# Norms of a second transformer block, scaled, turned and modulated by token halves with GpSimd taking the first half

## The chip, the cores and the metric

The kernel runs on one core of a Trainium2 chip. The metric is device microseconds (us) of one execution, as the median of several runs. In the text PE is TensorE (the matrix engine), PEld its weight loads, DVE is VectorE, ACT is ScalarE, POOL is GpSimd and SP the engine that issues the weight loads from memory.

## The reference

Two blocks of two layers each work on x, 256 tokens by 1024 features, in float32. The first block (latent attention, stick-breaking attention, retention, an MLP) ends in a final RMS norm and is not touched. The second block is this, for each layer:

```python
def second_block(x, c, ...):
    h = x
    cond = jax.nn.silu(c)
    for l in range(DEPTH):
        mod = cond @ ada_w[l] + ada_b[l]
        sh1, sc1, g1, sh2, sc2, g2, sh3, sc3, g3 = jnp.split(mod, N_MOD, axis=-1)
        hn = _modulate(_rms_norm(h, norm_g[l, 0]), sh1, sc1)
        h = h + 0.5 * g1[:, None, :] * _swiglu(hn, ffn1_w_in[l], ffn1_w_out[l])
        hn = _modulate(_rms_norm(h, norm_g[l, 1]), sh2, sc2)
        z = hn @ w_in[l]
        ...
        h = h + g2[:, None, :] * (mixed @ w_out[l])
        hn = _modulate(_rms_norm(h, norm_g[l, 2]), sh3, sc3)
        h = h + 0.5 * g3[:, None, :] * _swiglu(hn, ffn2_w_in[l], ffn2_w_out[l])
    return h

def _modulate(xn, shift, scale):
    return xn * (1 + scale[:, None, :]) + shift[:, None, :]
```

What is left out are four mixers on slices of z, joined in `mixed`. So there are three modulated norms per layer, n1, n2 and n3, six in all.

## The kernel before

Each engine has its own program, written out by hand in the order in which it runs; semaphores tie them together, and nothing reorders an engine's work.

**Weights.** Every weight chunk (128 x 2048) comes from memory into one of three raw slots, is rounded on ACT into a high part (`split_high`, lines 383 and 384, two halves of 1024 columns) and the rest is taken on DVE as a low part (`split_low_half`, line 405: raw minus high, both in SBUF). A product is three matmuls: high times high, high times low, low times high (`three`, lines 603 to 605). A chunk of an input projection is 8 feature tiles (kt) by 2 output tiles (ft) by 3, so 48 matmuls of 256 columns.

**A norm of the second block.** Tokens stand in the partitions, in two halves (tt = 0, 1) of 128 tokens; a piece is 128 tokens by 512 features. At the end of a stage DVE adds the four pieces to x (lines 2354 and 2356); ACT squares each piece and gives the half's reciprocal deviation when its second piece is there (`norm_square`, lines 465 to 470); DVE scales the half's two pieces into `h_temp` (`norm_unit`, line 478). `pe_norm` (line 491) turns them with 16 transposes into four banks: bank b holds the feature tiles 2b and 2b+1 with all 256 tokens, so no bank is full until the second half is turned. ACT modulates the tiles 0 to 3 (`norm_high`, line 532, 256 wide) and DVE the tiles 4 to 7 (`norm_low`, line 566); ACT rounds each tile to its high part (line 520), DVE takes the low part (line 572). Between them DVE does the two halves of the first chunk's low weights (line 405).

**Around it.** `pe_row` builds the stage's gate row on PE ahead of the transposes, and `act_row` (line 1904) copies it ahead of the modulation. `pe_keep` gives PE four small matmuls behind the transposes. The first chunk behind a norm (fg1_0, cg, fg2_0) goes through `pe_pair` with `h_wait`: the feature tiles 0 to 3 for the first output tile, each waiting for its low part, then 0 to 3 for the second output tile, then 4 to 7 in the same way once the chunk's second weight half is there:

```python
    for part in range(2):
        if part == 1:
            m.wait_split(pe, plan, name)
        for ft in range(2):
            for kt in range(4 * part, 4 * part + 4):
                if h_wait is not None and ft == 0:
                    pe.wait_ge(m["h_ready"], ...)
```

**POOL** has little to do: diagonals for the gate rows (line 1750), the conv taps' diagonals (line 2621), and, once per layer, the triangular mask of the gating weights (line 2643) and two small memsets that clear the conv's padding; mask and memsets run as soon as their rows are loaded, in the middle of the first FFN.

Of the kernel before, what the change touches and what calls it, by code (L numbers as in the profile page):

```python
# [23 lines left out]
P = 128  # L24
# [102 lines left out]
class Plan(Stage):  # L127
# [55 lines left out]
    "final": {"rstd_ready": 2, "x_ready": 4, "xn_ready": 4},  # L183
# [5 lines left out]
         "sum_ready": 8, "temp_act": 12, "temp_vec": 12, "top": 12, "turned": 8, "uH_ready": 22, "uL_ready": 22, "ws_ready": 1,  # L189
         "x_added": 12, "x_ready": 12, "xn_ready": 12, "y_copied": 4, "z_ready": 4, "z_rstd": 5, "z_sq": 4},  # L190
# [26 lines left out]
for _n, _w in (("norm", 24), ("ada_b", MOD), ("dqk", 2), ("dout", 1), ("conv_w", 62), ("conv_b", 2), ("cng", 2), ("cnb", 2), ("fqk", 2)):  # L217
# [19 lines left out]
    "y_copied", "y_ready", "yrstd_ready", "ysq_ready", "z_ready", "z_rstd", "z_sq", "xn_ready", "x_added",  # L237
# [3 lines left out]
class Machine:  # L241
# [104 lines left out]
    def wait_freed(self, eng, plan, name):  # L346

        if name in plan.norm_banks:
            k, b = plan.norm_banks[name]
            if plan.kind == 1:  # L350
                eng.wait_ge(self["h_ready"], plan.at("h_ready", 8 * k + 2 * b + 2))
            elif b < 2:
                eng.wait_ge(self["temp_act"], plan.at("temp_act", 4 * k + 2 * b + 2))
            else:
                eng.wait_ge(self["temp_vec"], plan.at("temp_vec", 4 * k + 2 * b - 2))
            return
# [123 lines left out]

def pe_norm(pe, m, plan, s, name, mods=None):
# [30 lines left out]
def norm_high(act, m, plan, k, name, gain, shift=None):  # L512

    def high(t):
        c = slice(t * T, (t + 1) * T)
        if t < 4:
            act.wait_ge(m["temp_act"], m.at("temp_act", 4 * k + t + 1))
        else:
            act.wait_ge(m["temp_vec"], m.at("temp_vec", 4 * k + t - 3))
        act.activation(m.hH[:, c], modulated(m, t), ACT.Copy).then_inc(m["hH_ready"], 1)  # L520

    def bank(t):
        m.wait_full(act, plan, f"{name}_{t // 2}")
        return m.bank(plan, f"{name}_{t // 2}")[:, (t % 2) * T:(t % 2 + 1) * T]

    if shift is None:
        for t in range(KT):
            high_plain(act, m, plan, name, t, gain(t))
        return
    for b in range(2):  # L530
        for t in (2 * b, 2 * b + 1):
            act.activation(modulated(m, t), bank(t), ACT.Identity, bias=shift(t), scale=gain(t)).then_inc(m["temp_act"], 1)
        high(2 * b)
        high(2 * b + 1)
# [25 lines left out]
def norm_low(dve, m, plan, k, name, gain, shift, weights=None):  # L560


    def temp(t):
        m.wait_full(dve, plan, f"{name}_{t // 2}")
        z = m.bank(plan, f"{name}_{t // 2}")[:, (t % 2) * T:(t % 2 + 1) * T]
        dve.tensor_scalar(modulated(m, t), z, gain(t), shift(t), ALU.mult, ALU.add).then_inc(m["temp_vec"], 1)  # L566

    def low(b):
        for t in (2 * b, 2 * b + 1):
            c = slice(t * T, (t + 1) * T)  # L570
            dve.wait_ge(m["hH_ready"], m.at("hH_ready", 8 * k + t + 1))
            dve.tensor_tensor(m.hL[:, c], modulated(m, t), m.hH[:, c].bitcast(F32), ALU.subtract).then_inc(m["h_ready"], 1)  # L572

    if shift is None:
        for b in range(4):
            low_plain(dve, m, plan, k, name, b, gain)
            if b == 1 and weights is not None:
                split_low_half(dve, m, plan, weights, 1)
    else:
        low(0)  # L580
        temp(4)
        temp(5)
        low(1)
        if weights is not None:
            split_low_half(dve, m, plan, weights, 1)
        temp(6)
        temp(7)
        low(2)
        low(3)
# [2408 lines left out]
```

## Time and profile before

| | us |
|---|---|
| median of 3 runs | 2006.41 |
| lowest, highest | 2005.88, 2006.75 |
| the profiled execution | 2007.09 |
| its span, first to last instruction | 2004.3 |
| PE busy in it | 1952.3 (97%) |
| DVE, ACT, POOL busy | 1444.8, 1148.6, 43.4 |
| mean granted clock of PE | 0.998 |

The profile is of one execution. The timeline names, for each piece of work, its start from the span's start, its length, and in brackets how long the engine stood idle before it and what ended that. Matmuls are pipelined: one of 256 columns is shown with 0.28 us although the next starts 0.12 us later. An operation of DVE or ACT likewise overlaps the next one a little, so where two of a kind are merged ("x2"), their common length is less than twice that of one; the distance between their starts is called the pitch. The granted clock is a share of full speed: 1.00 is 2.4 GHz.

### The profile page before, as it was taken

What the parts mean: (1) busy time and instruction counts of PE and PEld (TensorE: products, weight loads), DVE (VectorE), ACT (ScalarE), POOL (GpSimd) and SP (SyncE); (2) the same over time, 40 slices, a digit from 0 to 9 for tenths busy, and PEclk for the clock granted to TensorE, in tenths of its full rate; (3) what the DMA queues carried; (4) which work ended last, traced back from release to release, by engine and by line L of the source; (5) the groups of instructions that cost most, each with busy time, mean ns of one, the idle gap of its engine ahead of it and who ended that gap; (6) DMA issues with size and microseconds to landing.
All of it is one profiled execution on the core that took longest, in us unless ns stands there. A gap on an engine that the chain in (4) does not pass through costs nothing.

```text
span 2004.3 us, 33258 instructions
## 1 busy us (share of the span) xinstructions
PE 1952.3 (97%) x13792; PEld 1761.0 (88%) x13792; DVE 1444.8 (72%) x1922; ACT 1148.6 (57%) x1814; POOL 43.4 (2%) x32
## 2 busy tenths in 40 slices
PE   7999999999999999999899999999999999999999
PEld 7898888888989898888799988699989998878998
DVE  5756798888565788988756589765576657977555
ACT  6358845455436865454655566755565556566554
POOL 0100000000010000000000000000000100000000
PEclk9999999999999999999999999999999999999999
DMA  7453378996554356999455542365546554334553
GB/s 275 144 210 107 125 265 326 389 386 245 194 189 149 105 176 267 391 388 374 167 187 189 189 158 96 107 205 185 184 154 213 189 187 151 126 127 151 188 187 126
DMA packets 56164, 409.55 MB, mean 204 GB/s; under 512 B 6608, under 2 KB 6992, under 8 KB 7888
## 3 DMA queue, kind: packets, MB, share of 16 engines
q1 hardware_dynamic: 46512, 330.23, 46.5%
q10 hardware_dynamic: 9504, 77.21, 9.5%
q8 instruction: 109, 1.79, 0.3%
q14 instruction: 39, 0.32, 0.0%
HBM read 406.37 MB, written 1.05 MB: 203 GB/s over the span
## 4 chain that ended last, share of the span: by engine, by line
PE 79%; DVE 14%; ACT 5%; issue 2%; DMA 0%; DVEq 0%; ACTq 0%; SPq 0%
PE bank L603 25%; PE bank L605 24%; PE bank L604 24%; DVE weights_low L405 4%; ACT weights_high L383 1%; DVE work L2417 1%; DVE work L1517 1%; DVE scratch L1445 1%; ACT work L465 1%; PE bank L940 1%; DVE work L566 1%; DVE h_low L572 1%; ACT weights_high L384 0%; DVE work L1607 0%; DVE scratch L1602 0%
## 5 line engine op out<-in xcount | busy, mean ns | idle before, releaser
L405 DVE TENSOR_TENSOR weights_low<-raw_weights,weights_high 128x1024 fp32r<-128x1024 f32 x608 | 728.4, 1237 | 364.2 <-ACT weights_high L383 357.2
L603 PE MATMUL bank<-h_high,weights_high 128*128 128x256 f32 x3024 | 857.7, 284 | 15.0 <-DVE h_low L572 11.1
L605 PE MATMUL bank<-h_high,weights_low 128*128 128x256 f32 x3024 | 845.3, 280 | 0.0
L604 PE MATMUL bank<-h_low,weights_high 128*128 128x256 f32 x3024 | 844.7, 279 | 0.0
L383 ACT ACTIVATE weights_high<-raw_weights 128x1024 fp32r<-128x1024 f32 x296 | 313.4, 1059 | 619.6 <-PE bank L605 587.9
L603 PEld LDWEIGHTS bank<-h_high,weights_high 128*128 128x128 f32 x3024 | 567.9, 188 | 36.7 <-issue 17.0
L604 PEld LDWEIGHTS bank<-h_low,weights_high 128*128 128x128 f32 x3024 | 568.4, 188 | 2.9 <-issue 0.5
L605 PEld LDWEIGHTS bank<-h_high,weights_low 128*128 128x128 f32 x3024 | 568.6, 188 | 0.0
L384 ACT ACTIVATE weights_high<-raw_weights 128x1024 fp32r<-128x1024 f32 x296 | 309.0, 1044 | 0.0
L603 PE MATMUL bank<-weights_high,hidden_high 128*128 128x512 f32 x640 | 254.3, 397 | 5.1 <-DVE work L2491 2.9
L605 PE MATMUL bank<-weights_high,hidden_low 128*128 128x512 f32 x640 | 252.7, 395 | 0.0
L604 PE MATMUL bank<-weights_low,hidden_high 128*128 128x512 f32 x640 | 252.7, 395 | 0.0
L603 PEld LDWEIGHTS bank<-weights_high,hidden_high 128*128 128x128 f32 x640 | 120.0, 188 | 33.4 <-ACT work L2296 3.3
L1517 DVE SCALAR_TENSOR_TENSOR work<-work,small 128x2304 f32<-128x2304 f32 x56 | 146.5, 2616 | 3.5 <-DVE work L1517 0.5
L605 PEld LDWEIGHTS bank<-weights_high,hidden_low 128*128 128x128 f32 x640 | 120.0, 188 | 29.4
L604 PEld LDWEIGHTS bank<-weights_low,hidden_high 128*128 128x128 f32 x640 | 120.0, 188 | 26.1 <-issue 0.5
L603 PE MATMUL bank<-weights_high,h_high 128*128 128x256 f32 (+1 forms) x320 | 102.9, 322 | 1.0 <-DVE h_low L1178 0.7
L604 PE MATMUL bank<-weights_low,h_high 128*128 128x256 f32 (+1 forms) x320 | 100.7, 315 | 0.0
L605 PE MATMUL bank<-weights_high,h_low 128*128 128x256 f32 (+1 forms) x320 | 100.6, 314 | 0.0
L455 DVE SCALAR_TENSOR_TENSOR work<-bank,work 128x512 f32<-128x512 f32 x74 | 51.1, 691 | 31.2 <-ACT work L449 31.2
L603 PEld LDWEIGHTS bank<-weights_high,h_high 128*128 128x128 f32 x320 | 60.6, 189 | 9.3 <-issue 5.2
L605 PEld LDWEIGHTS bank<-weights_high,h_low 128*128 128x128 f32 x320 | 60.8, 190 | 4.4
(304 smaller groups left out, 1880.0 us busy)
## 6 DMA issues: line engine op xcount, KB each, us to landing
raw_weights<-in_stream SPq DMA_DIRECT2D x310, 1024.0 KB, 4.9
work<-in_ada ACTq DMA_DIRECT2D x64, 1152.0 KB, 9.4
consts<-in_consts SPq DMA_DIRECT2D x1, 2048.0 KB, 12.2
work<-in_row ACTq DMA_DIRECT2D x2, 836.0 KB, 5.5
x<-in_x SPq DMA_DIRECT2D x1, 1024.0 KB, 4.9
out_x<-x SPq DMA_DIRECT2D x4, 256.0 KB, 2.0
gain_row<-in_final SPq DMA_DIRECT2D x1, 512.0 KB, 12.8
vec<-in_vec SPq DMA_DIRECT2D x1, 169.0 KB, 12.1
```

What stands on the lines that cost most here:

```text
L383: act.activation(high[:, 0:SPLIT], raw[:, 0:SPLIT], ACT.Copy).then_inc(m["high_a"], 1)
L384: act.activation(high[:, SPLIT:CH], raw[:, SPLIT:CH], ACT.Copy).then_inc(m["high_b"], 1)
L405: dve.tensor_tensor(low[:, c], raw[:, c], high[:, c].bitcast(F32), ALU.subtract).then_inc(m.raw_done[plan.index[name] % RAW], 1)
L455: return dve.scalar_tensor_tensor(to, z, 0.0, to, ALU.min, ALU.subtract)
L465: step(act.activation(h_temp(m)[:, c], m.x[:, c], ACT.Square, accum_out=stat(m, tt, 0 if first else 1)))
L566: dve.tensor_scalar(modulated(m, t), z, gain(t), shift(t), ALU.mult, ALU.add).then_inc(m["temp_vec"], 1)
L572: dve.tensor_tensor(m.hL[:, c], modulated(m, t), m.hH[:, c].bitcast(F32), ALU.subtract).then_inc(m["h_ready"], 1)
L603: pe.matmul(out, aH, bH, start=start, stop=False, skip_group_check=True)
L604: pe.matmul(out, aH, bL, start=False, stop=False, skip_group_check=True)
L605: return pe.matmul(out, aL, bH, start=False, stop=stop, skip_group_check=True)
L940: pe.matmul(m.ps[7][r, c:c + 256], v[:, h * 64:h * 64 + 64], a[:, 0:256], start=True, stop=False, skip_group_check=True)
L1517: dve.scalar_tensor_tensor(ada_acc(m, q), ada_slot(m, i), ck, ada_acc(m, q), ALU.mult, ALU.add).then_inc(m["mac_done"], 1)
```

## The change

All six norms of the second block change; the first block keeps `pe_norm` and its own form of `norm_high` and `norm_low`.

- The banks are split by token half: bank 2 tt + (t // 4) holds four feature tiles of one half. The first half is turned and its banks are full before the second half is there.
- POOL scales the first half (`norm_first`), with its own semaphore `xn_first`; DVE scales the second half only. In DVE's order the first half of the first chunk's low weights stands where the first half's scaling stood; the second half of those weights moves behind the low parts 0 to 3.
- ACT and DVE modulate 128 columns at a time, the first half for all their tiles, then the second half. The high parts and low parts stay 256 wide.
- In the first chunk behind each norm PE takes the feature tiles in turn, both output tiles for each.
- `act_row` moves behind the norm and behind the weight rounding that follows it.
- On POOL the triangular mask and the memsets come behind the first half's scaling of n2.

```diff
+def norm_first(eng, m, s):
+    eng.wait_ge(m["rstd_ready"], m.at("rstd_ready", 2 * s + 1))
+    for half in range(2):
+        c = piece(m, 0, half)
+        eng.tensor_scalar(h_temp(m)[:, c], m.x[:, c], stat(m, 0, 3), None, ALU.mult).then_inc(m["xn_first"], 1)
+
+def pe_norm_halves(pe, m, plan, s, name):
+    for tt in range(2):
+        for t in range(KT):
+            b = f"{name}_{2 * tt + t // 4}"
+            if t % 4 == 0:
+                pe_begin(pe, m, plan, b)
+                signal = ("xn_first", "xn_ready")[tt]
+                pe.wait_ge(m[signal], m.at(signal, 2 * s + t // 4 + 1))
+            mm = pe.transpose(m.bank(plan, b)[:, (t % 4) * P:(t % 4) * P + P], h_temp(m)[:, tt * D + t * P:tt * D + t * P + P],
+                              m.const("ident"))
...
+def norm_high_halves(act, m, plan, k, name, gain, shift):
...
+    for t in range(4):
+        temp(0, t)
+    for pair in range(2):
+        temp(1, 2 * pair)
+        temp(1, 2 * pair + 1)
+        high(2 * pair)
+        high(2 * pair + 1)
     for t in range(4, KT):
         high(t)
...
+def norm_low_halves(dve, m, plan, k, name, gain, shift, weights):
...
+    for t in range(4, KT):
+        temp(0, t)
+    temp(1, 4)
+    temp(1, 5)
+    low(0)
+    low(1)
+    temp(1, 6)
+    temp(1, 7)
+    low(2)
+    low(3)
+    split_low_half(dve, m, plan, weights, 1)
+    for t in range(4, KT):
+        low(t)
...
     m.wait_split_first(pe, plan, name)
+    if plan.kind == 2 and h_wait is not None:
+        for kt in range(KT):
+            if kt == 4:
+                m.wait_split(pe, plan, name)
+            pe.wait_ge(m["h_ready"], m.at("h_ready", 8 * (int(h_wait[1]) - 1) + kt + 1))
+            t = slice(kt * T, (kt + 1) * T)
+            for ft in range(2):
+                c = slice(kt * 256 + ft * P, kt * 256 + ft * P + P)
+                mm = three(pe, m.bank(plan, name)[:, ft * T:(ft + 1) * T], wH[:, c], wL[:, c], m.hH[:, t], m.hL[:, t],
+                           kt == 0 and ft == 0, kt == KT - 1)
+        mm.then_inc(m.bank_full[plan.group[name] % 4], 1)
+        return
...
-    act_row(act, m, plan, 1)
     norm(1, "n2")
     at_event(split_high, act, m, plan, f"fd1_{FF2_TILES - 1}")
+    act_row(act, m, plan, 1)
...
-            norm_unit(dve, m, s, 0)
+            after, chunk = (plan, plan.split_index["cg"]) if n == 1 else (plan.next, 0)
+            split_low_half(dve, m, after, chunk, 0)
             norm_unit(dve, m, s, 1)
...
+        elif name == "n3_0":
+            norm_first(pool, m, 1)
         elif name == "n2_0":
+            norm_first(pool, m, 0)
 
             pool.wait_ge(m.rows_full, l * 16 + 16)
...
+    if plan.next is not None:
+        norm_first(pool, m, 2)
```

The order of DVE around n2 of layer 0, before: the last add to x, the four scalings, then the chunk's low weights (`weights_low`), the low parts of the tiles (`h_low`) and the modulation (`work<-bank`).

```order
L2356 TENSOR_TENSOR x<-x,scratch 128x512 [waits x_added]
L478 TENSOR_SCALAR work<-x,small 128x512 [waits rstd_ready]
L478 TENSOR_SCALAR work<-x,small 128x512
L478 TENSOR_SCALAR work<-x,small 128x512 [waits rstd_ready]
L478 TENSOR_SCALAR work<-x,small 128x512
L405 TENSOR_TENSOR weights_low<-raw_weights,weights_high 128x1024 [waits high_a]
L572 TENSOR_TENSOR h_low<-work,h_high 128x256 [waits hH_ready] x2
L566 TENSOR_SCALAR work<-bank,modx,mods 128x256 [waits bank_full0] x2
L572 TENSOR_TENSOR h_low<-work,h_high 128x256 [waits hH_ready] x2
L405 TENSOR_TENSOR weights_low<-raw_weights,weights_high 128x1024 [waits high_b]
L566 TENSOR_SCALAR work<-bank,modx,mods 128x256 [waits bank_full1] x2
L572 TENSOR_TENSOR h_low<-work,h_high 128x256 [waits hH_ready] x4
```

And now, the same place (L404, L477, L605 and L611 are the lines of the changed kernel for L405, L478, L566 and L572):

```order
L2404 TENSOR_TENSOR x<-x,scratch 128x512 [waits x_added]
L404 TENSOR_TENSOR weights_low<-raw_weights,weights_high 128x1024 [waits high_a]
L477 TENSOR_SCALAR work<-x,small 128x512 [waits rstd_ready]
L477 TENSOR_SCALAR work<-x,small 128x512
L605 TENSOR_SCALAR work<-bank,modx,mods 128x128 [waits bank_full3] x4
L605 TENSOR_SCALAR work<-bank,modx,mods 128x128 [waits bank_full1] x2
L611 TENSOR_TENSOR h_low<-work,h_high 128x256 [waits hH_ready] x2
L605 TENSOR_SCALAR work<-bank,modx,mods 128x128 [waits bank_full1] x2
L611 TENSOR_TENSOR h_low<-work,h_high 128x256 [waits hH_ready] x2
L404 TENSOR_TENSOR weights_low<-raw_weights,weights_high 128x1024 [waits high_b]
L611 TENSOR_TENSOR h_low<-work,h_high 128x256 [waits hH_ready] x4
```

The first weight half has moved ahead of the scaling, two scalings are gone, the second weight half stands behind four low parts, and eight narrow modulations stand for four wide ones, six of them ahead of the first low part.

The order of POOL in the second block's first layer, before, from the gate row's diagonal of n2 (`scratch<-consts,mods`) over the conv taps (`work<-consts,vec`) to the mask and the memsets:

```order
L1750 TENSOR_TENSOR scratch<-consts,mods 128x1024 [waits modx_ready,bank_full0]
L2621 TENSOR_TENSOR work<-consts,vec 128x1024 [waits bank_full0]
L2621 TENSOR_TENSOR work<-consts,vec 128x1024 [waits bank_full2]
L2643 TENSOR_TENSOR work<-work,consts 128x512 [waits rows_full]
L2644 MEMSET work 128x30
L2645 MEMSET work 128x30
L1750 TENSOR_TENSOR scratch<-consts,modx 128x1024 [waits modx_ready,down_used]
```

And now, from there to the scaling for n3:

```order
L1798 TENSOR_TENSOR scratch<-consts,mods 128x1024 [waits modx_ready,bank_full0]
L2668 TENSOR_TENSOR work<-consts,vec 128x1024 [waits bank_full0]
L2668 TENSOR_TENSOR work<-consts,vec 128x1024 [waits bank_full2]
L485 TENSOR_SCALAR work<-x,small 128x512 [waits rstd_ready]
L485 TENSOR_SCALAR work<-x,small 128x512
L2693 TENSOR_TENSOR work<-work,consts 128x512 [waits rows_full]
L2694 MEMSET work 128x30
L2695 MEMSET work 128x30
L1798 TENSOR_TENSOR scratch<-consts,modx 128x1024 [waits modx_ready,down_used]
L485 TENSOR_SCALAR work<-x,small 128x512 [waits rstd_ready]
L485 TENSOR_SCALAR work<-x,small 128x512
```

The mask and the memsets now stand behind a wait for the norm's first half.

## Rows read from the trace of the kernel before

**Rows 1.** The page: an engine's busy us, share of the span, instructions.

```profile
PE 1952.3 (97%) x13792; PEld 1761.0 (88%) x13792; DVE 1444.8 (72%) x1922; ACT 1148.6 (57%) x1814; POOL 43.4 (2%) x32
```

**Rows 2.** Timeline of PE, n2 of layer 0: start us, us, engine, line, operation.

```profile
1169.34 1.09 PE L491 MATMUL bank<-consts,work 128*128 128x128 f32 x8 [0.35 <-DVE work L478]
...
1171.75 0.36 PE L603 MATMUL bank<-h_high,weights_high 128*128 128x256 f32 x1 [0.86 <-DVE h_low L572]
...
1173.23 0.39 PE L603 MATMUL bank<-h_high,weights_high 128*128 128x256 f32 x1 [0.54 <-DVE h_low L572]
...
1176.04 0.36 PE L603 MATMUL bank<-h_high,weights_high 128*128 128x256 f32 x1 [0.42 <-DVE h_low L572]
...
1178.94 0.28 PE L603 MATMUL bank<-h_high,weights_high 128*128 128x256 f32 x1
```

**Rows 3.** Timeline of ACT, n2 of layer 0, from the first half's deviation on.

```profile
1165.76 0.20 ACT L470 ACTIVATE small<-small 128x1 f32<-128x1 f32 x1
...
1168.56 0.20 ACT L470 ACTIVATE small<-small 128x1 f32<-128x1 f32 x1
1168.67 1.06 ACT L1904 ACTIVATE gain_row<-bank 128x512 f32<-128x512 f32 x2
1169.82 1.02 ACT L532 ACTIVATE work<-bank,mods,modx 128x256 f32<-128x256 f32 x2
1170.73 0.71 ACT L520 ACTIVATE h_high<-work 128x256 fp32r<-128x256 f32 x2
```

**Rows 4.** Timeline of DVE, n2 of layer 0, from the last add on.

```profile
1166.69 0.69 DVE L2356 TENSOR_TENSOR x<-x,scratch 128x512 f32<-128x512 f32 x1
...
1168.80 0.88 DVE L478 TENSOR_SCALAR work<-x,small 128x512 f32<-128x512 f32 x2 [0.62 <-ACT small L470]
1169.60 1.22 DVE L405 TENSOR_TENSOR weights_low<-raw_weights,weights_high 128x1024 fp32r<-128x1024 f32 x1
1171.17 0.76 DVE L572 TENSOR_TENSOR h_low<-work,h_high 128x256 fp32r<-128x256 f32 x2 [0.36 <-ACT h_high L520]
1171.85 0.99 DVE L566 TENSOR_SCALAR work<-bank,modx,mods 128x256 f32<-128x256 f32 x2
1172.76 0.76 DVE L572 TENSOR_TENSOR h_low<-work,h_high 128x256 fp32r<-128x256 f32 x2
```

**Rows 5.** Who waited for line L572, whole span: us in total, times.

```profile
  PE bank L603: 11.1, 18
```

**Rows 6.** Groups of DVE by form: busy us, mean ns, idle before.

```profile
L2558 DVE TENSOR_REDUCE small<-bank 128x1 f32<-128x256 f32 x24 | 10.0, 415 | 0.0
...
L2557 DVE TENSOR_REDUCE small<-bank 128x1 f32<-128x128 f32 x24 | 6.8, 285 | 2.5 <-PE bank L2012 2.5
```

**Rows 7.** DVE L405 (ns min/median/max) and timelines of POOL and DVE, layer 0.

```profile
L405 DVE TENSOR_TENSOR weights_low<-raw_weights,weights_high x608: 1209/1221/2922, 11.4 to 1991.6; 128x1024 fp32r<-128x1024 f32 x152
...
1064.63 1.90 POOL L2621 TENSOR_TENSOR work<-consts,vec 128x1024 f32<-128x1024 f32 x1 [15.00 <-PE bank L605]
1066.49 2.29 POOL L2643 TENSOR_TENSOR work<-work,consts 128x512 f32<-128x512 f32 x1
...
1065.83 1.78 DVE L405 TENSOR_TENSOR weights_low<-raw_weights,weights_high 128x1024 fp32r<-128x1024 f32 x1 [2.76 <-ACT weights_high L383]
...
1067.53 2.33 DVE L405 TENSOR_TENSOR weights_low<-raw_weights,weights_high 128x1024 fp32r<-128x1024 f32 x1
```

**Rows 8.** Groups of POOL by form: busy us, mean ns, idle before.

```profile
L1772 POOL TENSOR_TENSOR work<-work,trig 128x512 f32<-128x512 f32 x2 | 2.5, 1268 | 12.1 <-PE bank L1001 12.1
L1768 POOL TENSOR_TENSOR work<-work,trig 128x256 f32<-128x256 f32 x2 | 1.4, 717 | 0.0
```

**Rows 9.** Stretches: length, busy us of PE, PEld, DVE, ACT, POOL; PEclk, DMA.

```profile
1168.40:1171.80 3.40, 2.19 (x19) 1.79 (x17) 2.64 (x5) 3.29 (x10) 0.00 (x0) 1.00 0.02 5
1250.00:1253.80 3.80, 1.90 (x19) 1.73 (x18) 3.63 (x12) 3.51 (x12) 0.00 (x0) 1.00 0.00 0
1253.80:1257.20 3.40, 3.40 (x15) 2.75 (x16) 3.15 (x11) 2.11 (x4) 0.00 (x0) 0.50 0.86 267
```

More of the change, by code:

```diff
@@ L509, in pe_turn_x, with norm_high, norm_bank, modulated_half @@
             mm.then_inc(m.bank_full[plan.group[name] % 4], 1)
-def norm_high(act, m, plan, k, name, gain, shift=None):
-    def high(t):
[L515 to L534, printed above, removed]
+def norm_high(act, m, plan, name, gain):
+    for t in range(KT):
+        high_plain(act, m, plan, name, t, gain(t))
+def norm_bank(m, plan, name, tt, t):
+    return m.bank(plan, f"{name}_{2 * tt + t // 4}")[:, (t % 4) * P:(t % 4) * P + P]
+def modulated_half(m, tt, t):
+    return m.work[:, 12800 + t * T + tt * P:12800 + t * T + tt * P + P]
+def norm_high_halves(act, m, plan, k, name, gain, shift):
+    def temp(tt, t):
+        m.wait_full(act, plan, f"{name}_{2 * tt}")
+        act.activation(modulated_half(m, tt, t), norm_bank(m, plan, name, tt, t), ACT.Identity, bias=shift(t),
+                       scale=gain(t)).then_inc(m["temp_act"], 1)
+    def high(t):
+        signal = ("temp_act", "temp_vec")[t // 4]
+        act.wait_ge(m[signal], m.at(signal, 8 * k + 4 + t % 4 + 1))
+        act.activation(m.hH[:, t * T:(t + 1) * T], modulated(m, t), ACT.Copy).then_inc(m["hH_ready"], 1)
+    for t in range(4):
[5 more added lines that the diff above has]
+        high(2 * pair + 1)
     for t in range(4, KT):
@@ L557, in modulated, with norm_low, temp, low @@
     return m.work[:, 12800 + t * T:12800 + (t + 1) * T]
[L560 to L584, printed above, removed]
-            split_low_half(dve, m, plan, weights, 1)
[L586 to L589, printed above, removed]
+def norm_low(dve, m, plan, k, name, gain, weights):
+    for b in range(4):
+        low_plain(dve, m, plan, k, name, b, gain)
+        if b == 1:
+            split_low_half(dve, m, plan, weights, 1)
+def norm_low_halves(dve, m, plan, k, name, gain, shift, weights):
+    def temp(tt, t):
+        m.wait_full(dve, plan, f"{name}_{2 * tt + 1}")
+        dve.tensor_scalar(modulated_half(m, tt, t), norm_bank(m, plan, name, tt, t), gain(t), shift(t), ALU.mult,
+                          ALU.add).then_inc(m["temp_vec"], 1)
+    def low(t):
+        c = slice(t * T, (t + 1) * T)
+        dve.wait_ge(m["hH_ready"], m.at("hH_ready", 8 * k + t + 1))
+        dve.tensor_tensor(m.hL[:, c], modulated(m, t), m.hH[:, c].bitcast(F32), ALU.subtract).then_inc(m["h_ready"], 1)
+    for t in range(4, KT):
[11 more added lines that the diff above has]
+        low(t)
 def pe_begin(pe, m, plan, name):
```

43 lines of the change are left out of this document (22 added, 21 removed).

## Prediction

> **What bounds the kernel now.** I read the busy shares first: TensorE (PE) is busy 97% of a 2004.3 us span, GpSimd (POOL) 2% [rows 1]. So only the places where PE stands still can give time back. The second block has six norms (n1, n2, n3 in two layers), each followed by the first weight chunk that uses it. I take n2 of layer 0 as the pattern; the other five have the same waits within 0.1 us.
>
> On PE [rows 2] the gate rows, two runs of eight transposes and then nothing until 1171.75, when the first matmul of chunk "cg" starts. It halts twice more, before 1173.23 and before 1176.04, and the next chunk starts at 1178.94. So "cg" lasts 7.19 us. Its 48 matmuls at a pitch of 0.1175 us (24 of them lie between 1176.04 and 1178.94, with a slow restart of 0.08) would be 5.64, so 1.55 us are waits. Over all norms PE's matmuls wait 18 times, three per norm, for the low halves of L572 [rows 5].
>
> What comes ahead stands on ACT [rows 3] and DVE [rows 4]: the second half's reciprocal deviation is ready at 1168.76 (1168.56 + 0.20); DVE scales that half at 1168.80; PE turns it; ACT copies the gate row meanwhile, modulates at 1169.82, rounds at 1170.73; DVE takes the low half at 1171.17, and PE starts 0.16 us after it ends. Afterwards DVE does everything in turn (two modulated tiles, two low halves, a weight half, two tiles, four low halves), and PE's later halts end with DVE.
>
> **The change part by part: one norm without disturbance.** Everything up to 1168.76 stays. The first half's scaling leaves DVE for POOL (PE's new wait for it holds up only transposes that come ahead of the second half's anyway), and the first weight half takes its place behind the adds (0.88 us out, 1.22 in [rows 4, 7]): from about 1167.3 to 1168.5, inside DVE's old idle time before 1168.80. The gate-row copy (1.06 us on ACT) moves behind the norm; the row's readers, the adds of the stage's end, come much later, so I cost it at nothing. In its place stand four 128-wide modulations. Two 256-wide ones last from 1169.82 to the next start at 1170.73, a pitch of 0.46; the row copy (512 wide, two in 1.06) against the rounding (256 wide, two in 0.71) says about 0.09 per 128 columns, so 0.37 each: 1.5 us, to 1170.3, then two more to 1171.0, then the rounding of tile 0, done at 1171.4.
>
> DVE is later than that. It scales from 1168.80 (two ops, next start 1169.60, so one lasts 0.88 - 0.40 = 0.48). Its 256-wide modulation has a pitch of 0.45 (1171.85 to 1172.76 for two), its low half one of 0.34 (1171.17 to 1171.85); the reductions over 128 and 256 columns of a bank differ by 0.13 us [rows 6], so a 128-wide one costs 0.32. Four of the first half end the queue at 1170.88, two of the second at 1171.52, then the low half of tile 0 (0.42) ends at 1171.94 and PE starts at 1172.10: **0.35 us later** than before. But with the feature tiles in turn PE now needs one low half per six matmuls (0.70 us) where DVE gives one per 0.34. DVE: low 0 and 1 to 1172.20, two modulations to 1172.84, low 2 and 3 to 1173.52, the second weight half (now behind them, 1.14) to 1174.66, low 4 ends 1175.08. PE reaches tile 4 at 1174.92, waits 0.32 for that and for the weight half, and is not halted again. End: 1172.10 + 5.64 + 0.32 + 0.10 for restarts = 1178.16, against 1178.94: **0.78 us gained**, six times 4.7 us at the very most. Behind the norm PE runs without a gap, so this time is kept. The following weight halves on ACT and DVE start no later than before against PE.
>
> **What POOL's reading costs.** DVE and POOL were hardly ever at work together before. Where they were, they excluded each other [rows 7]: an L405 alone takes 1.22 (median); begun while POOL's L2621 still ran for 0.70 us it took 1.78, so it was held 0.56 (the hold ends 0.14 before POOL's record does). POOL's L2643 then waited for it, and the second L405 waited for L2643 and took 2.33. They take turns, whole instructions at a time. The Trainium skill says the same (SBUF — State Buffer, "Who interferes with whom": a VectorE instruction with two SBUF inputs and a GpSimd instruction that reads SBUF block each other fully, whichever issues first); the trace agrees, and it speaks against putting POOL beside the last add and the weight half.
>
> POOL has no TENSOR_SCALAR before. Bounds: DVE's own, 0.48 [rows 4], and POOL's two-input TENSOR_TENSOR of 512 columns, 1.27 [rows 8]. The 256-wide one takes 0.72, so 0.17 is fixed and 1.10 goes with two operands per element; with one operand I take half: 0.17 + 0.55 = **0.72 us**, nearer to that row since it is the same engine. By the skill (GPSIMD Engine Reference, "Elementwise — side-by-side cycle accounting", 769 ns for 512 elements in a tight loop) it would be 0.77, no run here shows it, and the sum would be 0.3 us worse.
>
> With 0.72, POOL starts when the first half's deviation is ready (1165.96, say 1166.04), and its first op lets go at about 1166.62. DVE's last add with two SBUF inputs comes at 1166.69 and goes in. POOL's second op follows from 1167.38 to 1168.10; the weight half, which asked at 1167.3, gets in at about 1168.0 and frees DVE at 1169.14 instead of 1168.5. The scaling that stood at 1168.80 starts 0.34 late, and all behind it. Gain 0.78 - 0.34 = 0.44, for n3 of both layers and n1 of layer 1: 1.32 us. In n1 of layer 0 no adds stand there, only the weight half ahead of POOL: the full 0.78.
>
> In n2 there is more. POOL's triangular mask (L2643, 1.27 alone) stood in the middle of the FFN; it is now queued behind POOL's scaling, which waits for the deviation. Its own readers (convolution, gating) come only after the chunks cg and ca, but it takes the next turn, 1169.14 to 1170.27, and only then DVE scales: 1.47 late. 0.78 - 1.47 = -0.69, twice: -1.38.
>
> Sum: 0.78 + 1.32 - 1.38 = **0.7 us gained**. The profiled execution took 2007.09 us (span 2004.3) and the median of the runs is 2006.41; I take the difference off the median: **2005.7**.
>
> With both ends, by the same turns: at 0.48 POOL's second op is in before the last add and holds it 0.2; the plain norms gain 0.57, and n2, where the mask goes in ahead of the weight half, loses 0.17: sum 2.15 gained (2004.3). At 1.3 the first op holds the add 0.5 and the second the weight half to 1170.1; the plain ones lose 0.55, n2 loses 1.72, the first gains 0.37: 4.7 lost (2011.1). A 128-wide modulation that is 0.05 off moves six of them per norm, 1.8 us in all.
>
> **Rivals.** (A) *The turns cost nothing*: POOL's ops fall between DVE's, or the mask goes in after the scaling. All six norms gain 0.78: 2001.7. For it: DVE is idle for 0.6 us ahead of 1168.80; against: rows 7. Chance 0.16; faster by over 0.2% (4.0 us, about what a measurement can tell from no change) in three quarters of it.
> (B) *Slower: POOL takes as long for one operand as for two.* Then it holds the last add itself, and with it the second deviation on which everything hangs: 2011.1 as above. It decides from about 1.2 us per op upward. For: its fixed software part is unknown for this op; against: one read less. Chance 0.14.
> (C) *The clock falls in the longer pauses.* In the trace PE's granted clock is 0.50, i.e. 1.2 GHz, from 1253.8 to 1257.2, behind 3.8 us in which PE was busy for 1.90; around the norms, with 2.19 of 3.4 busy, it stays at 2.4 GHz [rows 9]. In n2 the pause between the two transposes grows by about 1.4 us. A fall costs up to half of 3.4 us; in both n2 and one other norm: 5.1 less the 0.7, 2010.8; one alone, 2007.4, lies within the forecast. Chance of two or more 0.08. The skill (TensorE: Matmul & The Clock Gate, "HAM oscillation — how this bites in real kernels") has idle gaps between bursts bring the clock down; here one row shows it and the norms before do not.
> (D) *It doesn't do what it says*: DVE's low halves still come in bunches and PE halts as often, on top of a start 0.35 later: six times 0.35 plus the turns in n2, 2.1 + 2.9: about 2011.4. Against: the low halves come at half of PE's pitch. Chance 0.04.
>
> **How the numbers follow.** Forecast (turns eat most of the gain, 2004.3 to 2008): 0.58. A 0.16, B 0.14, C 0.08, D 0.04. Faster by over 0.2%: 0.12 from A. Slower: B nearly whole 0.11, C 0.02, D 0.02, together 0.15. The rest, 0.73, is within 0.2%. The range, 2002.0 to 2010.0, takes in the forecast and the near parts of A and C, and leaves out the ends of A, B and D.
>
> **What would show it.** In the changed profile: POOL's two TENSOR_SCALARs per norm near 0.72 us each; the weight half or the last add behind them longer than 1.22 or 0.69; in n2 the mask ahead of DVE's scaling, and the first matmul some 1.8 us later after the last FFN matmul than before; in the first chunk a single halt, at tile 4. PE's waits for the low half drop from 18 to about 12. Wrong it would be if POOL's ops last over 1.2 us, if the mask follows the scaling, or if rows with a clock of 0.50 appear in the norms.

## The result and the profile after

The changed kernel takes 2011.04 us (median of 9 runs, 2007.74 to 2015.49), the kernel before, timed beside it, 2006.41 (9 runs, 2003.70 to 2009.13): a ratio of 1.0021, 95% interval 1.0012 to 1.0030. It is slower, by 4.6 us in the medians and 4.2 by the ratio; the interval is clear of no change and takes in the bound of 0.2%. The median lies 1 us above the range of the prediction.

The page of the changed kernel, to be held against [rows 1], and what PE waited for in the whole span (us in total, times, longest), to be held against [rows 5]:

```profile
PE 1961.5 (97%) x13792; PEld 1769.9 (88%) x13792; DVE 1442.6 (72%) x1934; ACT 1153.7 (57%) x1838; POOL 64.9 (3%) x44
```

```profile
PE bank L497 <- POOL work L485: 10.3, 6, 2.0
PE bank L639 <- DVE h_low L611: 4.1, 8, 1.2
```

PE's waits for low parts fell from 18 (11.1 us) to 8 (4.1 us). In their place stands a wait that did not exist: six times, for POOL's scaling (line 485). How long that operation takes (ns: least, median, most), and the timelines of POOL, ACT (the second deviation), DVE and PE at n2 of layer 0 (start us, us), to be held against [rows 2 to 4]:

```profile
L485 POOL TENSOR_SCALAR work<-x,small x12: 1561/1615/2609, 974.8 to 1816.8; 128x512 f32<-128x512 f32 x12
```

```profile
1167.84 1.56 POOL L485 TENSOR_SCALAR work<-x,small 128x512 f32<-128x512 f32 x1 [99.53 <-ACT small L469]
1169.38 2.61 POOL L485 TENSOR_SCALAR work<-x,small 128x512 f32<-128x512 f32 x1
1171.95 1.26 POOL L2693 TENSOR_TENSOR work<-work,consts 128x512 f32<-128x512 f32 x1
```

```profile
1170.34 0.20 ACT L469 ACTIVATE small<-small 128x1 f32<-128x1 f32 x1
```

```profile
1168.47 0.69 DVE L2404 TENSOR_TENSOR x<-x,scratch 128x512 f32<-128x512 f32 x1
1169.08 1.22 DVE L404 TENSOR_TENSOR weights_low<-raw_weights,weights_high 128x1024 fp32r<-128x1024 f32 x1
1170.57 0.95 DVE L477 TENSOR_SCALAR work<-x,small 128x512 f32<-128x512 f32 x2 [0.28 <-ACT small L469]
1173.25 1.36 DVE L605 TENSOR_SCALAR work<-bank,modx,mods 128x128 f32<-128x128 f32 x4 [1.73 <-PE bank L497]
```

```profile
1169.55 0.63 PE L497 MATMUL bank<-consts,work 128*128 128x128 f32 x4
1172.13 2.79 PE L497 MATMUL bank<-consts,work 128*128 128x128 f32 x12 [1.96 <-POOL work L485]
...
1176.16 0.36 PE L639 MATMUL bank<-h_high,weights_high 128*128 128x256 f32 x1 [0.56 <-DVE h_low L611]
```

POOL's first scaling lasts from 1167.84 to about 1169.4 (1.56 us; PE's four transposes follow at 1169.55). The second lasts 2.61, to 1171.99. DVE is in time: its scaling begins at 1170.57, as soon as the second deviation is there (1170.34 + 0.20), and is over at 1171.52. But PE works in order, and its transposes of DVE's half are queued behind the four that wait for POOL. So the transposes start at 1172.13. PE stands still for 1.95 or 1.96 us there in five of the six norms; in n1 of layer 0, where POOL's operations take 1.66 and 1.56, for 0.56.

The third line of PE's timeline has a second loss in it: twelve transposes in 2.79 us, where eight took 1.09 in [rows 2]. The granted clock tells why (stretches as in [rows 9]; the first is this norm, the second the first chunk behind n1 of layer 1):

```profile
1171.80:1175.20 3.40, 3.07 (x15) 3.10 (x16) 1.60 (x5) 1.23 (x5) 1.54 (x4) 0.51 0.00 0
```

```profile
1498.20:1501.60 3.40, 3.40 (x16) 3.40 (x17) 3.40 (x9) 3.40 (x8) 0.00 (x0) 0.50 0.00 0
```

That is 1.2 GHz in place of 2.4, behind a pause in which PE had only four transposes to do. In the profiled execution the five norms with the long wait have such a stretch at the wait's end or shortly behind it, and none of the kernel before had one. n1 of layer 0 has one too, but ahead of the transposes: the gate row's four matmuls take 3.22 us, behind a wait of 1.99 us for DVE that the kernel before has as well. turn_alone (below), in which POOL scales nothing, shows the same fall at the same place; the first line is the changed kernel, the second turn_alone:

```profile
973.36 3.22 PE L1939 MATMUL bank<-scratch,consts 128*128 128x512 f32 x4 [1.99 <-DVE x L2788]
```

```profile
970.62 2.94 PE L1903 MATMUL bank<-scratch,consts 128*128 128x512 f32 x4 [1.99 <-DVE x L2748]
```

So this sixth fall does not come from POOL's scaling.

The table is worked out from the timelines of every kernel: from the start of the last matmul ahead of n2 of layer 0 to the first matmul of chunk "cg" (A), from there to the first of the next chunk (B), and A + B summed over the six norms; then the ratio to the kernel before, timed beside it.

| kernel | A, n2 | B, n2 | sum of six | median | ratio (95%) |
|---|---|---|---|---|---|
| before | 6.21 | 7.20 | 84.4 | 2006.41 | |
| changed | 8.85 | 6.02 | 91.5 | 2011.04 | 1.0021 (1.0012 to 1.0030) |
| keep_busy | 7.91 | 6.02 | 87.5 | 2009.95 | 1.0011 (1.0001 to 1.0020) |
| half_behind | 8.96 | 6.02 | 91.7 | 2014.95 | 1.0041 (1.0028 to 1.0055) |
| pool_two | 8.37 | 6.02 | 84.9 | 2007.95 | 1.0003 (0.9994 to 1.0012) |
| two_mask | 7.27 | 5.91 | 82.6 | 2004.44 | 0.9988 (0.9979 to 0.9997) |
| dve_first | 6.97 | 6.02 | 81.1 | 2001.64 | 0.9975 (0.9965 to 0.9985) |
| dve_act | 6.99 | 5.92 | 81.5 | 2003.09 | 0.9979 (0.9971 to 0.9988) |
| dve_bunched | 6.96 | 6.27 | 82.8 | 2005.39 | 0.9990 (0.9981 to 0.9999) |
| turn_alone | 6.21 | 7.08 | 84.3 | 2007.33 | 1.0000 (0.9991 to 1.0008) |
| turn_low | 6.21 | 7.28 | 85.2 | 2008.23 | 1.0002 (0.9992 to 1.0012) |
| turn_act | 6.21 | 6.83 | 82.2 | 2005.17 | 0.9987 (0.9978 to 0.9996) |

The sum explains the times: for every other kernel its difference from 84.4 lies within the interval of the ratio. For the changed kernel it is more, 91.5 - 84.4 = 7.1 us: its profiled execution (2015.49) took 8.4 more than that of before; 1.7 of these lie ahead of the first norm, where the profiled executions differ from one another by up to 3.9 us. That execution is the longest of the nine and has the lowest mean clock (0.992, the others 0.995 to 0.996); the median is 4.6 higher. It has seven stretches of 3.41 us at 1.2 GHz around the norms, which the profiled execution of the kernel before (0.998) has not. If the 0.006 between those two mean clocks goes with seven stretches, the 0.002 to 0.003 by which the other eight executions lie below 0.998 go with two to four: an estimate from these means. So most executions lose less to the clock than the profiled one.

### The profile page after: what moved, and what is told of

It is laid out like the page before. It is cut to its first block, busy times and chain, and to the rows that moved or that the text cites. A ratio compares the mean times of both kernels' runs of the same rounds, so it can differ in the third digit from the quotient of the medians.

```text
span 2013.4 us, 33318 instructions
## 1 busy us (share of the span) xinstructions
PE 1961.5 (97%) x13792; PEld 1769.9 (88%) x13792; DVE 1442.6 (72%) x1934; ACT 1153.7 (57%) x1838; POOL 64.9 (3%) x44
## 3 DMA queue, kind: packets, MB, share of 16 engines
HBM read 406.37 MB, written 1.05 MB: 202 GB/s over the span
## 4 chain that ended last, share of the span: by engine, by line
PE 56%; issue 25%; DVE 13%; ACT 4%; POOL 2%; DMA 1%; POOLq 0%; DVEq 0%; ACTq 0%; SPq 0%
PE bank L639 17%; PE bank L641 16%; PE bank L640 16%; DVE weights_low L404 3%; ACT weights_high L382 1%; POOL work L485 1%; DVE work L2466 1%; DVE scratch L1493 1%; DVE work L1565 1%; PE bank L988 1%; DMA raw_weights<-in_stream 1%; DVE work L605 1%; ACT weights_high L383 0%; DVE work L1655 0%; DVE scratch L1650 0%
## 5 line engine op out<-in xcount | busy, mean ns | idle before, releaser
L404 DVE TENSOR_TENSOR weights_low<-raw_weights,weights_high 128x1024 fp32r<-128x1024 f32 x608 | 725.9, 1233 | 370.9 <-ACT weights_high L382 364.4
```

The costliest lines, as they stand in the source:

```text
L404: dve.tensor_tensor(low[:, c], raw[:, c], high[:, c].bitcast(F32), ALU.subtract).then_inc(m.raw_done[plan.index[name] % RAW], 1)
```

## Experiments

The names of the runs stand in the table. The theory from this profile: POOL's operation is slow, DVE's weight half holds its second one, PE waits for it with the other half's transposes behind, and the wait brings the clock down. Against it: the finer modulation and DVE's new order make the loss, or the clock's fall only fills waits.

### half_behind: what holds POOL's second operation

```diff
-            split_low_half(dve, m, after, chunk, 0)
             norm_unit(dve, m, s, 1)
+            split_low_half(dve, m, after, chunk, 0)
```

The same at n3 and at n1 of layer 0.

> The changed kernel, with DVE's first weight half (L404) put behind the scaling of the second token half, at all six norms, so that GpSimd's second scaling op no longer runs beside it. In the changed kernel's trace that op takes about 2.57 us where the first takes 1.6. Theory 1 (the weight half holds it): the second op falls to about 1.6 us, PE's last transposes come some 1.0 us earlier, DVE's scaling beside it grows from 0.95 to about 1.3, and the time is 2007 to 2011 us, since the weight half now stands ahead of DVE's modulations. Theory 2 (DVE's scaling, which also reads only SBUF, holds it): the op stays at 2.4 us or more and the time is 2012 us or more.

POOL's operation, and PE and DVE at n3 of layer 0:

```profile
L485 POOL TENSOR_SCALAR work<-x,small x12: 1562/1563/1602, 971.6 to 1813.5; 128x512 f32<-128x512 f32 x12
```

```profile
1298.37 1.50 PE L497 MATMUL bank<-consts,work 128*128 128x128 f32 x12 [0.91 <-POOL work L485]
1299.71 0.61 PE L1946 MATMUL bank<-consts 128*128 128x128 f32 x4
1302.42 0.36 PE L639 MATMUL bank<-h_high,weights_high 128*128 128x256 f32 x1 [2.10 <-DVE h_low L611]
```

```profile
1298.81 1.22 DVE L404 TENSOR_TENSOR weights_low<-raw_weights,weights_high 128x1024 fp32r<-128x1024 f32 x1
1299.95 2.00 DVE L605 TENSOR_SCALAR work<-bank,modx,mods 128x128 f32<-128x128 f32 x6
```

All twelve operations now take 1.56 to 1.60, so it was the weight half that held the second one, by 1.05 us: theory 1 on the cause. Its time was wrong (2014.95 against 2007 to 2011). The weight half cannot be hidden behind the scaling either: it pushes DVE's six modulations back to 1299.95, and PE, which had its transposes 1 us earlier, waits 2.10 us for the first low part. At n3 of layer 0, where no clock falls, A + B is 13.86 us against 13.92 in keep_busy (below), so the move gives nothing and costs nothing. What it loses is in part the clock, which falls in three of its six norms (n1 of both layers and n3 of layer 1), and in part n2: there POOL, done earlier, takes its mask between DVE's two scaling operations, which last 2.18 us together in place of 1.04 at n3, and A + B is 14.98 and 14.87. POOL and DVE at n2 of layer 0:

```profile
1168.23 1.43 POOL L2693 TENSOR_TENSOR work<-work,consts 128x512 f32<-128x512 f32 x1
```

```profile
1167.90 2.18 DVE L477 TENSOR_SCALAR work<-x,small 128x512 f32<-128x512 f32 x2 [1.41 <-ACT small L469]
```

### keep_busy: what the clock costs

```diff
+                if tt == 0 and t == 4 and keep is not None:
+                    if s >= 0 or plan.l > 0:
+                        pe.wait_ge(m["x_added"], m.at("x_added", 4 * s + 4))
+                    pe_keep(pe, m, keep, 8)
```

> The changed kernel, with eight dummy 128x128 matmuls on PE at each norm, ahead of its wait for GpSimd's second scaling op (in the five later norms behind a wait for the last add's first step, which is done by then). They fill about 2 us of that wait of 2.0 to 2.6. Theory 1 (the clock that falls in the wait costs time on top of the wait): the stretches at a granted clock of 0.50 around the norms (seven of 3.41 us in the changed kernel's trace) go, the transposes and the first chunk run at full pitch, and the time falls by about 4 us, to 2007. Theory 2 (the slow transposes and matmuls only fill waits that are there anyway): the stretches go but the time stays at 2011 within 1 us. Where the stretches stay, the dummies do not hold the clock.

PE at n2 of layer 0, and the granted clock where the chunk begins:

```profile
1167.94 1.95 PE L1950 MATMUL bank<-consts 128*128 128x128 f32 x16
1169.97 1.53 PE L501 MATMUL bank<-consts,work 128*128 128x128 f32 x12
...
1173.15 0.35 PE L643 MATMUL bank<-h_high,weights_high 128*128 128x256 f32 x1 [1.20 <-DVE h_low L615]
```

```profile
1172.00:1175.40 3.40, 2.25 (x20) 2.28 (x21) 3.40 (x10) 3.40 (x11) 0.00 (x0) 1.00 0.00 0
```

The sixteen small matmuls (`pe_keep` is called with 8, and the trace shows two for each) fill the wait, no norm shows the lower clock any more, and twelve transposes take 1.53 in place of 2.79. The sum of the six falls from 91.5 to 87.5, 4.0 us, as theory 1 has it, in this one execution. By the ratios (1.0011 against 1.0021) it is about 2 us, between the two theories, and the two intervals overlap; the changed kernel's profiled execution is its worst. Of the 3.1 us that are left (87.5 - 84.4), 0.7 are the dummies' own: in n1 of layer 0, where the wait was short, the transposes now stand behind them (A + B 18.01, against 17.33 in the changed kernel and 17.30 before). In the other five norms A + B is 0.4 to 0.5 us longer than before: 2.4 us of bare wait. So the changed kernel's 7.1 us are 2.4 of wait and 4.7 of clock, all in these five norms.

### dve_first: the same change without POOL

```diff
-            norm_first(pool, m, 0)
...
+            norm_first(dve, m, s)
             split_low_half(dve, m, after, chunk, 0)
             norm_unit(dve, m, s, 1)
```

> The changed kernel, with the first token half's scaling back on DVE, behind the last add and ahead of the weight half; banks by half, the 128-wide modulations, the moved row copy and the first chunk's tiles in turn stay. Theory 1 (GpSimd's slow scaling and PE's wait for it make the loss): no wait of PE on GpSimd, no clock of 0.50 in the norms; the weight half now ends 0.5 us later than DVE's second scaling could start, so per norm 0.78 - 0.5 = 0.3 us are gained against the kernel before, together 1.7: about 2004.7 us. Theory 2 (the finer modulations and the order on DVE make the loss, whoever scales): 2009 us or more, with the first matmul of the chunk 1.5 us or more later than before.

What PE waited for, then DVE and PE at n2 of layer 0:

```profile
PE bank L639 <- DVE h_low L611: 6.9, 7, 1.1
PE bank L497 <- DVE work L477: 5.5, 6, 1.2
```

```profile
1164.46 0.87 DVE L485 TENSOR_SCALAR work<-x,small 128x512 f32<-128x512 f32 x2
1165.25 1.22 DVE L404 TENSOR_TENSOR weights_low<-raw_weights,weights_high 128x1024 fp32r<-128x1024 f32 x1
1166.39 0.87 DVE L477 TENSOR_SCALAR work<-x,small 128x512 f32<-128x512 f32 x2
```

```profile
1167.01 1.06 PE L497 MATMUL bank<-consts,work 128*128 128x128 f32 x8 [0.86 <-DVE work L477]
...
1169.65 0.36 PE L639 MATMUL bank<-h_high,weights_high 128*128 128x256 f32 x1 [1.13 <-DVE h_low L611]
```

Theory 1. DVE's scaling starts 0.43 later after the last FFN matmul than before (3.70 us against 3.27), PE's first matmul comes 0.76 later than before, the chunk lasts 6.02, so A + B is 12.99 against 13.41: 0.42 gained, 3.3 us in six. The time is 2001.64, faster than both kernels (interval 0.9965 to 0.9985, a gain of 3 to 7 us). POOL's mask, which has no scaling ahead of it any more, runs in the FFN again (at 1063.64). So the rest of the change, without POOL's scaling and the mask behind it, gains; how and where the first half is scaled decides the sign.

### dve_bunched, turn_alone, turn_low, turn_act: what the turn is worth

dve_bunched is dve_first with the old order of tiles; turn_alone is the kernel before with the new order alone.

> The run before (the changed kernel with the first half's scaling on DVE), with the first chunk's tiles in the old order again: tiles 0 to 3 for one output half, then for the other. It tells what the turn is worth once GpSimd is out. Theory 1 (worth a part): PE halts before tile 2 for 0.6 us and shortly again behind, the chunk takes 6.4 to 6.6 us in place of 6.0, and the time is about 2004 us. Theory 2 (the gain is that of the halves and the turn adds nothing): 2001.6 within 1 us. Theory 3 (the turn carries it all): 2006 us or more.

> The kernel before, with only the first chunk's feature tiles taken in turn (six matmuls per tile, both output halves); everything else as before. Theory 1 (DVE's order limits the chunk: the low halves of tiles 4 to 7 stand behind the weight half and two modulations): PE halts once, ahead of tile 4, until about 4.1 us after its first matmul; the chunk stays at 7.0 to 7.2 us and the time at 2006 within 1 us. Theory 2 (the order on PE alone takes the waits out): the chunk falls to about 6.0 us and the time by 6 times 1.2, to about 1999.

The halt of the first, ahead of tile 2, and of the second, ahead of tile 4, on PE:

```profile
1174.48 0.39 PE L639 MATMUL bank<-h_high,weights_high 128*128 128x256 f32 x1 [0.28 <-DVE h_low L611]
```

```profile
1175.15 0.35 PE L603 MATMUL bank<-h_high,weights_high 128*128 128x256 f32 x1 [1.13 <-DVE h_low L572]
```

In dve_bunched the chunk takes 6.27 in place of 6.02: the turn is worth 0.25 us per norm there, less than expected, and 1.7 us in the sum (the time is 2005.39, where about 2004 was expected); PE's waits for low parts are 12 without the turn and 7 with it. In turn_alone it is worth nothing that the runs can tell (0.9991 to 1.0008), as theory 1 said: two halts become one of 1.4 us (from start to start of the matmuls around it), because DVE gives low part 4 no earlier. So the halves, with DVE's order, gain about half of dve_first's 3.3 us by themselves, and the turn gives the other half only on top of them. The next two try to free DVE without halves. In turn_low, beside the turn (`low(2)` is the low parts of the tiles 4 and 5):

```diff
+        low(2)
         temp(6)
         temp(7)
-        low(2)
         low(3)
```

> The kernel before, with the first chunk's tiles in turn and, on DVE, the low halves of tiles 4 and 5 ahead of the modulations of tiles 6 and 7. Theory 1 (DVE's order held the turn back): low half 4 ends about 3.3 us after the first matmul in place of 4.1, PE's halt ahead of tile 4 falls from 1.3 to about 0.6 us, the chunk lasts 6.5 us and the time is about 2003 us. Theory 2 (another wait, such as the weight half, ends last there): the chunk stays at 7.1 us and the time at 2006 or more.

turn_act has the turn, the row copy behind the norm, ACT beside DVE for half of the second scaling, and DVE's order by tile:

```diff
+def act_scale(act, m, s):
+    act.wait_ge(m["rstd_ready"], m.at("rstd_ready", 2 * s + 2))
+    c = piece(m, 1, 1)
+    act.activation(h_temp(m)[:, c], m.x[:, c], ACT.Copy, scale=stat(m, 1, 3)).then_inc(m["xn_act"], 1)
...
+        temp(4)
+        low(0)
+        low(1)
+        split_low_half(dve, m, plan, weights, 1)
+        low(2)
+        low(3)
+        temp(5)
+        low(4)
...
```

> The kernel before with four edits: the first chunk's tiles in turn; the gate-row copy behind the norm; ACT, which makes the deviation and is free there, scales the second half of the second token half beside DVE (a signal of its own for PE); and DVE's order is one modulation, two low halves, the weight half, two low halves, then modulation and low half in turn. Theory 1 (DVE's work between the second deviation and tile 4 is what bounds the chunk): DVE's first weight half ends 0.4 us earlier, PE starts where it did before, halts about 0.35 us, and the chunk lasts about 6.1 us; six times 1.1 us, so about 2000. Theory 2 (ACT, which rounds and modulates in the same stretch, becomes the bound, or its scaling is no faster): the chunk stays over 6.7 us or starts 0.5 us later, and the time is 2003 or more.

PE of turn_low (the halt ahead of tile 4, then the start of the next chunk), its ACT, and PE of turn_act at the next chunk:

```profile
1174.80 0.35 PE L603 MATMUL bank<-h_high,weights_high 128*128 128x256 f32 x1 [0.22 <-DVE h_low L572]
...
1178.70 0.36 PE L603 MATMUL bank<-h_high,weights_high 128*128 128x256 f32 x1 [0.62 <-DVE weights_low L405]
```

```profile
1175.47 0.87 ACT L520 ACTIVATE h_high<-work 128x256 fp32r<-128x256 f32 x2 [2.22 <-DVE work L566]
1176.25 1.04 ACT L383 ACTIVATE weights_high<-raw_weights 128x1024 fp32r<-128x1024 f32 x1
```

```profile
1178.86 0.36 PE L638 MATMUL bank<-h_high,weights_high 128*128 128x256 f32 x1 [0.61 <-DVE weights_low L405]
```

In turn_low the halt ahead of tile 4 falls as expected, from 1.4 to 0.5 us, and the time does not: DVE's modulations of tiles 6 and 7 are later, ACT idles 2.22 us for them (1.55 in turn_alone) with the next weights' rounding queued behind, and PE waits for those weights at the next chunk (0.9 us from the last matmul to the first). A new wait takes what the old one gave. turn_act has the same wait at the same place and keeps 0.37 us per norm; its chunk (6.83 us) and time (2005.17) are those of theory 2, and ACT is the bound, though not by its scaling: PE starts where it did before (6.21) and does not halt within the chunk, and what is late is the rounding that ACT has queued behind its wait for DVE.

### pool_two and two_mask: GpSimd's operation by its form

```diff
-        eng.tensor_scalar(h_temp(m)[:, c], m.x[:, c], stat(m, 0, 3), None, ALU.mult)
+        eng.tensor_tensor(h_temp(m)[:, c], m.x[:, c], stat(m, 0, 3).to_broadcast([P, 512]), ALU.mult)
```

> The changed kernel, with GpSimd's scaling as an operation of two tensors (the deviation broadcast along the row) in place of one with a scalar per partition. Theory 1 (it is the scalar form that takes 1.56 us, where the two-tensor form took 1.27 at the same size): the ops fall to about 1.27 us and PE's wait by some 0.6 us per norm, and the time to about 2008. Theory 2 (GpSimd takes that long for any such op here): 1.5 us or more and 2011 us. Theory 3 (with two tensors it also holds DVE's adds and weight half, as it did with L2621 and L2643): DVE's adds beside it take 1.2 us or more in place of 0.69 and the time is 2012 us or more.

POOL and DVE at n2 of layer 0:

```profile
1166.99 2.48 POOL L485 TENSOR_TENSOR work<-x,small 128x512 f32<-128x512 f32 x2 [99.51 <-ACT small L469]
1169.43 2.24 POOL L2693 TENSOR_TENSOR work<-work,consts 128x512 f32<-128x512 f32 x1
```

```profile
1167.64 0.93 DVE L2404 TENSOR_TENSOR x<-x,scratch 128x512 f32<-128x512 f32 x1
1168.50 2.06 DVE L404 TENSOR_TENSOR weights_low<-raw_weights,weights_high 128x1024 fp32r<-128x1024 f32 x1
1170.48 1.98 DVE L477 TENSOR_SCALAR work<-x,small 128x512 f32<-128x512 f32 x2
```

The first operation takes 1.04 us in place of 1.56 and the second 1.49 in place of 2.61: theory 1, and further than it had it (the time is 2007.95). Theory 3's hold is there beside it, smaller on the adds than it had it (1.2 or more): the last add takes 0.93 (0.69 alone), the weight half 2.06 (1.22 alone), the mask 2.24 (1.26), DVE's scaling 1.98 (0.87). Here the engines hold each other. The mask stands ahead of DVE's scaling, and n2 is longer than n3 (A + B 14.39 against 13.28). two_mask puts it in the FFN again:

```diff
-            norm_first(pool, m, 0)
             pool.wait_ge(m.rows_full, l * 16 + 16)
...
+            norm_first(pool, m, 0)
```

> The run with GpSimd's scaling as an operation of two tensors, with its triangular mask (and the two memsets behind it) ahead of the scaling again, so that it runs in the middle of the FFN. It tells whether the mask, queued between GpSimd's scaling and DVE's, is what makes n2 longer there: from the last FFN matmul to the second chunk n2 takes 14.39 us in that run where n3 and n1 of layer 1 take 13.28. Theory 1 (the mask takes the turn ahead of DVE's second scaling, as the prediction had it): n2 falls to 13.28 as well, and the time by 2 times 1.1, to about 2005.7. Theory 2 (n2 is longer for another reason, such as the convolution's rows): n2 stays at 14.4 and the time at 2008.

```profile
1166.40 2.06 DVE L404 TENSOR_TENSOR weights_low<-raw_weights,weights_high 128x1024 fp32r<-128x1024 f32 x1
1168.38 0.87 DVE L477 TENSOR_SCALAR work<-x,small 128x512 f32<-128x512 f32 x2
```

DVE's scaling is back at 0.87 and n2 at 13.18: theory 1. With these two edits the change is faster than the kernel before (0.9979 to 0.9997) even with POOL.

### dve_act: a try at more

> The changed kernel with the first half's scaling on DVE, and with the second half of the second token half scaled by ACT, beside DVE's. Theory 1 (DVE's work between the second deviation and the low half of tile 4 bounds norm and chunk): DVE is 0.4 us earlier everywhere, PE's first matmul 0.3 us earlier, the chunk lasts 6.0 us, and from the last FFN matmul to the second chunk it takes 12.6 us in place of 12.95: about 2.0 us less in all, 1999.6. Theory 2 (ACT's op of 0.7 us delays its modulations, and so the rounded tile that the first low half waits for, by as much): the first matmul is no earlier and the time stays at 2001.6 or more.

ACT at n2 of layer 0, with act_scale as above:

```profile
1168.19 0.72 ACT L491 ACTIVATE work<-x,small 128x512 f32<-128x512 f32 x1
1168.81 2.19 ACT L567 ACTIVATE work<-bank,mods,modx 128x128 f32<-128x128 f32 x6
1170.87 0.74 ACT L573 ACTIVATE h_high<-work 128x256 fp32r<-128x256 f32 x2
```

Theory 2: ACT's operation delays its modulations and the rounded tile. A stays at 6.99; the ratio, 0.9979, is not told apart from that of dve_first (0.9975). dve_first stays the best.

## Why the prediction was wrong

The sum of the prediction has four terms: 0.78 gained per norm, the turns with POOL, the mask, and no change of clock. Step by step:

- **The length of POOL's operation, 0.72 with 0.48 and 1.27 as ends: this step failed, with its bounds.** It is 1.56, and 2.61 beside the weight half. The upper end was the two-operand form of [rows 8], taken for a ceiling since there is "one read less". pool_two shows that here the operand count orders them the other way: the two-tensor form of the same scaling takes 1.04. The Trainium skill (GPSIMD Engine Reference, "Elementwise — side-by-side cycle accounting") has 0.77 us for 512 elements in a tight loop; the trace differs, and the trace decides. All three signs that the prediction named for being wrong came: operations over 1.2 us, the mask behind the scaling, and rows with a clock of 0.50 in the norms.
- **"PE's new wait for it holds up only transposes that come ahead of the second half's anyway": failed with the first.** It is true while POOL is done before DVE's second scaling. At 1.56 + 2.61 POOL ends 0.46 us after it (1171.99 against 1171.52), and PE's order turns a side branch into the path. Rival B had the condition (over 1.2 us per operation) but not the way: it let POOL delay the last add and with it DVE. That its 2011.1 is the time measured is luck. The second deviation comes 3.23 us after the last FFN matmul in both kernels (1168.76 - 1165.53, 1170.54 - 1167.31), and DVE scales at once.
- **The turns, 0.34 per norm: wrong for this form.** In the changed kernel POOL's one-tensor operation did not hold the last add (0.69 beside it) nor the weight half (1.22); it was itself held by the weight half. With the two-tensor form the holds of [rows 7] are there. The Trainium skill (SBUF — State Buffer, "Who interferes with whom") has a VectorE instruction with two SBUF inputs contend with a GpSimd instruction that reads SBUF, and the order of issue decide which of them is blocked. pool_two's trace agrees (the add behind POOL's operation 0.93, the weight half 2.06); with the one-tensor form the trace agrees only where DVE was first.
- **The mask, -1.38 of the sum: nothing in the changed kernel.** It began at 1171.95, when DVE's scaling had ended at 1171.52; in keep_busy n2 and n3 differ by 0.01 us. The mechanism exists and has the size that was given to it: 1.1 us per n2, once POOL's scaling is short enough (pool_two against two_mask, and half_behind's n2 against its n3).
- **The clock (rival C, 0.08 for two or more): underrated.** It came in five norms of the profiled execution by POOL's wait and cost 4.7 us there, 0.9 for each, and about 2 by the ratios. [rows 9] had a fall of the clock behind a pause; the pauses were reckoned with the short POOL operation, and the long one made PE's wait between the two halves' transposes 1.95 us, where the kernel before had 0.35.
- **The norm without disturbance: right, as far as dve_first shows it.** There the first matmul is 0.76 late; the prediction's 0.35 and the 0.43 of the later scaling give 0.78. The chunk lasts 6.02 with one halt, ahead of tile 4, against 6.06 (5.64 + 0.32 + 0.10). The halt is so short (0.33 us from start to start) that mostly it is not among the listed waits for low parts: they are 8 in the changed kernel and 7 in dve_first, not 12.

So the loss of 7.1 us in the profiled execution is 2.4 of bare wait for POOL, net of what the halves gain, and 4.7 of clock.

As far as these traces go, it is the order that decides whether the one-tensor form is held. It was held where the weight half was already at work when it began: the second operation of five norms (0.92 us of the weight half were left at 1169.38, and it was held 1.05) and the first of n1 of layer 0 (0.23 left at 974.78, held 0.10). The last add and the weight half began while POOL's first operation was at work (1168.47 and 1169.08, POOL from 1167.84 to 1169.40), and neither was lengthened. No add of two SBUF tensors was at work when such an operation began, so the adds are no exception that the runs show. Not settled is why the two-tensor form holds a DVE operation that comes behind it and the one-tensor form does not.

## What to carry to other kernels

Work handed to an idle engine is not off the path if an engine that works in order waits for it ahead of other work; price it by the handed-over work's latest end, not by its length alone. An operation form that a trace does not show has no upper bound by analogy: when its price decides the sign, take both forms and measure them. And look at what an engine has queued behind a wait that an edit lengthens: in turn_low and turn_act the next chunk's weights stood there.

## What the hardware showed that was not expected

- POOL, 128x512 float32 from and to SBUF: 1.56 us with a scalar per partition, 1.04 with the same scalar broadcast as a second tensor, 1.27 with two full tensors [rows 8].
- The one-tensor form with a DVE add of two SBUF tensors begun behind it: 1.56 and 0.69, both as alone; begun itself behind DVE's weight half of 1024 columns: 2.61 and 1.22. The two-tensor form ahead of the same add: 1.04 and 0.93 for the add; behind that add and ahead of the weight half: 1.49, and 2.06 for the weight half.
- Sixteen small matmuls (1.95 us) in PE's wait of 1.95 us kept the clock at 2.4 GHz in the five norms of one profiled execution; without them it fell to 1.2 in each of the five in another. By the estimate from the mean clocks it does not fall in every norm of every execution.
